# Dilated attention: score products of even and odd heads in turn, and row minima and sums in a ring of small tiles

## What was changed

The two loops of the score products change places, so that a product of an even head (rows 0 to 63) is followed by one of an odd head (rows 64 to 127). Row minima and row sums go to a tile of their own, with four slots, and are copied into the result rows once per tile of rows. The wait for the store of the result rows moves from ahead of the minima to ahead of the first write of a unit's result.

```diff
+        stat = env.sb(ctx, "row_stats", [P, 4, 2 * H1])
...
                 sp.wait_ge(pvc.h, pvc.at(u + 1))
-                sp.wait_ge(ex.h, ex.at(4 * (u + 1)))
...
             def scores(u):
...
-                for odd in range(2):
-                    for j in range(2):
+                for j in range(2):
+                    for odd in range(2):
                         pair, lo = 2 * hh + j, HD * odd
                         mm = pe.matmul(ps[2 * (u % 2) + odd][:, j * 2 * P:j * 2 * P + w * P],
...
             def minima(u):
...
-                if hh == 0 and u >= 4:
-
-                    i = (u // 2) % 2
-                    dve.wait_ge(rs[i].h, rs[i].at(16 * (u // 4)))
...
-                                                 res[:, (u // 2) % 2, H1 * HD + h:H1 * HD + h + 1]).then_inc(sm_.h, 1)
+                                                 stat[:, (u // 2) % 4, h:h + 1]).then_inc(sm_.h, 1)
...
             def keep(u):
...
+                if hh == 0 and u >= 4:
+                    i = (u // 2) % 2
+                    dve.wait_ge(rs[i].h, rs[i].at(16 * (u // 4)))
+                if hh == 1:
+                    dve.wait_ge(ex.h, ex.at(4 * (u + 1)))
+                    dve.tensor_copy(res[:, (u // 2) % 2, H1 * HD:RW], stat[:, (u // 2) % 4, :])
                 dve.tensor_copy(res[:, (u // 2) % 2, hh * 4 * HD:(hh + 1) * 4 * HD], pv[u % 2][:, 0:4 * HD]).then_inc(pvc.h, 1)
...
-                                           bias=res[:, (u // 2) % 2, H1 * HD + h:H1 * HD + h + 1], scale=-1.0,
-                                           accum_out=res[:, (u // 2) % 2, H1 * HD + H1 + h:H1 * HD + H1 + h + 1])\
+                                           bias=stat[:, (u // 2) % 4, h:h + 1], scale=-1.0,
+                                           accum_out=stat[:, (u // 2) % 4, H1 + h:H1 + h + 1])\
```

## What the kernel has to compute

```python
DILATED_PATTERNS = ((128, 1), (512, 4), (2048, 16))     # window, dilation

def dilated_attention(q, k, v, window, dilation):
    ...
    scores = jnp.einsum('bhrnqd,bhrnkd->bhrnqk', qb, kc, preferred_element_type=jnp.float32)
    ...
    scores = jnp.where(valid, scores, NEG_INF)
    m = jnp.max(scores, axis=-1, keepdims=True)
    p = jnp.exp(scores - m)
    denom = jnp.sum(p, axis=-1, keepdims=True)
    out = jnp.einsum('bhrnqk,bhrnkd->bhrnqd', p, vc.astype(jnp.float32)) / denom
    lse = (m + jnp.log(denom))[..., 0]
    return from_blocks(out), from_blocks(lse)
```

## Baseline

| | before |
|---|---|
| median of 3 runs (lowest to highest) | 5659.86 us (5658.45 to 5660.29) |
| the profiled execution's own time | 5654.59 us |
| its span | 5652.2 us |
| granted TensorE clock, mean of the span | 0.947 |
| the dilated stage's score products, first to last start | 950.3 to 1415.5 us |
| TensorE busy from 1000 to 1300 us | 98.96, 92.88 and 100.00 us of each 100 |
| VectorE busy there | 55.98, 46.97 and 48.19 us |
| ScalarE busy there | 53.64, 45.34 and 45.62 us |

### One profiled run, no edit

One profiled execution on the slowest core, in us unless ns is written; L12 is line 12 of the kernel. 1 busy time (PEld: TensorE's weight loads), 2 busy tenths in 40 slices (PEclk: granted clock), 3 DMA queues, 4 the chain that ended last, 5 costly groups with the idle time before them and its releaser, 6 DMA issues. The chain is left out here.

```text
span 5652.2 us, 67843 instructions
## 1 busy us (share of the span) xinstructions
PE 4974.5 (88%) x26717; PEld 3406.5 (60%) x26717; DVE 2412.2 (43%) x4905; ACT 1588.9 (28%) x3017; POOL 1133.0 (20%) x1207
## 2 busy tenths in 40 slices
PE   4888998999686998799999988969988899999889
PEld 2336887877334865583454476758656645544767
DVE  3230022544554465753543046334556645520554
ACT  2231101544124411222333133134111224421331
POOL 1000011000001011143775000010221428860000
PEclk8998999999897999899999999979999899999999
DMA  4001102233432000010000110330000100001112
GB/s 177 5 11 42 53 26 79 84 102 94 153 116 91 23 1 9 1 53 17 12 10 20 51 45 25 114 123 16 9 9 1 49 17 10 12 16 58 45 64 93
DMA packets 155901, 273.43 MB, mean 48 GB/s; under 512 B 12444, under 2 KB 91588, under 8 KB 154948
## 3 DMA queue, kind: packets, MB, share of 16 engines
q1 hardware_dynamic: 143204, 254.42, 13.2%
q10 hardware_dynamic: 12384, 14.68, 0.7%
HBM read 204.12 MB, written 64.95 MB: 48 GB/s over the span
## 5 line engine op out<-in xcount | busy, mean ns | idle before, releaser
L2225 POOL TENSOR_TENSOR y_t<-y_t,weight_ring 128x512 f32<-128x512 f32 x352 | 446.7, 1290 | 73.2 <-ACT weight_ring L2195 68.6
L2243 DVE TENSOR_REDUCE y_t<-ps_max 128x2 f32<-128x1024 f32 x256 | 313.4, 1224 | 331.8 <-PE ps_max L2052 331.8
L1331 DVE TENSOR_TENSOR features_low<-h_t,features_high 128x1024 fp32r<-128x1024 f32 x260 | 304.0, 1171 | 352.2 <-ACT features_high L1296 351.6
L659 PE MATMUL ps_proj<-weight_ring,h_t 128*128 128x256 f32 x2048 | 448.5, 381 | 2.7 <-PE ps_proj L659 2.2
L659 PEld LDWEIGHTS ps_proj<-weight_ring,h_t 128*128 128x128 f32 x2048 | 388.8, 191 | 57.7 <-issue 5.4
L1268 PE MATMUL ps_proj<-features_high,weights_high 128*128 128x512 f32 (+1 forms) x880 | 345.1, 392 | 59.8 <-DVE features_low L1331 30.5
L1296 ACT ACTIVATE features_high<-h_t 128x1024 fp32r<-128x1024 f32 x260 | 259.7, 1001 | 418.5 <-PE ps_proj L1268 356.6
L1268 PE MATMUL ps_proj<-features_high,weights_low 128*128 128x512 f32 (+1 forms) x880 | 339.6, 386 | 0.0
L1268 PE MATMUL ps_proj<-features_low,weights_high 128*128 128x512 f32 (+1 forms) x880 | 338.8, 385 | 0.0
L1474 PE MATMUL ps_s<-qf,kb 64*128 64x128 f32 x3456 | 251.4, 285 | 62.6 <-DVE scores_t L1642 57.3
L1453 PE MATMUL ps_f<-h_t,weight_ring 128*128 128x512 f32 (+1 forms) x640 | 290.5, 586 | 14.4 <-DVE state L1614 14.4
(11 more groups left out here) (329 smaller groups left out, 8911.0 us busy)
## 6 DMA issues: line engine op xcount, KB each, us to landing
weight_ring<-in_w_in_dram SPq DMA_DIRECT2D x40, 1024.0 KB, 5.9
weight_ring<-in_w_mod_dram SPq DMA_DIRECT2D x48, 512.0 KB, 4.0
x_rows<-h_rows SPq DMA_DIRECT2D x32, 512.0 KB, 6.4
t_rows<-t_rows SPq DMA_DIRECT2D x64, 256.0 KB, 2.7
x_res<-h_rows SPq DMA_DIRECT2D x32, 512.0 KB, 3.2
res<-result SPq DMA_DIRECT2D x48, 264.0 KB, 2.1
res_rows<-res SPq DMA_DIRECT2D x48, 264.0 KB, 3.8
h_t<-v_rows SPq DMA_DIRECT2D x3, 4096.0 KB, 14.2
```

What stands on the lines that cost most here:

```text
L659: mm = pe.matmul(ps[u % 4][:, 0:GC], hT[:, k, t * P:(t + 1) * P], w[:, k, :], start=(k == 0), stop=(k == KT - 1))
L1331: dve.tensor_tensor(self.fl[:, s % NB, :, 0:n], self.hT[:, k0:k0 + KS, c0:c0 + n], self.fh[:, s % NB, :, 0:n].bitcast(F32), ALU.subtract). ...
L2225: pool.tensor_tensor(acc[g % 2][:, kv, :], before, pT[s % 3][:, kv, :], ALU.add).then_inc(pa.h, 1)
L2243: ins = dve.tensor_reduce(part[:, g % 2, t, c, :].rearrange("p (v i) -> p v i", v=2)[:, :, i], pM[:, :, 0:n], AXX, ALU.max)
```

## Timing with the edit

About level: a run takes 0.35% less time than it did.

| | before | after |
|---|---|---|
| median, five runs each | 5659.86 us (5649.47 to 5660.83) | 5632.69 us (5625.09 to 5638.57) |
| profiled execution, its span | 5654.59, 5652.2 us | 5629.75, 5627.9 us |
| granted clock, mean of the span | 0.947 | 0.947 |
| dilated stage, first to last group of turned probabilities | 953.7 to 1420.1, 466.4 us | 956.4 to 1394.0, 437.6 us |
| of these: first, second, third pattern | 169.0, 176.9, 120.4 us | 162.9, 167.6, 107.1 us |

The ratio of the times is 0.9965, 95% interval 0.9951 to 0.9979: faster by about 20 us (12 to 28), where 76 us were forecast. The medians alone differ by 27.2 us. The stage itself became 28.8 us shorter (466.4 - 437.6).

The account below looks back on a forecast made before the run. The prediction took TensorE to bound the dilated stage. Shorter scores with 128 keys (22 us) and 256 keys (48 us) and the moved wait (6 us) summed to 76 us, so 5584 us, range 5560 to 5610.

Parts of the forecast that it names:

- the three terms: Dilated stage: 22 us from scores with 128 keys, 48 us from scores with 256 keys, 6 us from the wait.
- the 6 us for a wait: VectorE's wait for the store of result rows: one unit later, minima free of it, some 6 us back.
- the other two: Score products on TensorE: 0.53 us less for each of 42 units (22 us), 0.88 for each of 54 (48 us).
- TensorE bounds the stage, so what leaves the scores leaves the time.: Dilated stage: 256-key units take 5.80 us without idle time between groups, 2.13 us of it scores; 1.17 us with 128 keys.
- Products in alternating halves of the rows overlap: Eight score records: 0.71 us in the later, alternating stage against 1.24 here; 22 us at 128 keys, 48 at 256.
- 0.57 of their time: Ratio assumed to hold for 256-key scores: 2.20 us become 1.26; 1.38 if each product's two passes stay in sequence.
- 0.88 us for each of 54 units of 256 keys: Score products with 256 keys on TensorE: the saving taken per unit, 48 us together.
- The wait for the store is worth 6 us.: It holds VectorE for 95.3 us, little reaching TensorE; moved one unit later, some 6 us come back.
- TensorE's 14.5 us of waiting for copied probabilities: The part of VectorE's store wait taken to reach TensorE, up to 6.0 us at a time, where transfers crowd.
- VectorE and ScalarE keep up, and the added copy costs nothing.: About 2 us spare per 256-key unit, some 0.8 with 128; the 16-column copy, 48 times, lies in VectorE's idle time.

## Looking back

### Why the prediction was wrong

The direction was right and the size was not: 5584 us forecast, with a range of 5560 to 5610, and 5632.69 us measured. The direction came out right by the smallest of the three terms, the 6 us for a wait; the other two, 70 of the 76 us, were not there. The main cause of what was measured is one wait that moved: VectorE's wait for the store of the result rows no longer stands ahead of the row minima. Put back there alone, in the otherwise changed kernel, it took the time back to that of the kernel before (ratio 1.0004, interval 0.9993 to 1.0016), and the stage from 437.6 to 467.6 us, where the kernel before had 466.4.

- *TensorE bounds the stage, so what leaves the scores leaves the time.* Right: where queries and keys were read side by side (which computes scores of other tokens) and the score records of a unit fell by 1.05 us (256 keys) or 0.52 us (128 keys), units fell from 5.80 to 4.74 us and from 3.50 to 2.99 us, and the stage by 44.1 us. But TensorE had waits in the stage before, worth the 28.8 us that the change won; the units of 5.80 us that the prediction went by were the ones without them.
- *Products in alternating halves of the rows overlap, so eight score records take 0.57 of their time: 70 us of the forecast.* This step failed. The order alone, in the kernel before, gave 5647.65 us against 5647.68 (ratio 0.9998, interval 0.9986 to 1.0009). The 0.71 us of the later stage had been set against 1.24 us of the third pattern. But that stage reads its columns next to each other, and the third pattern reads every 16th token. Two things differed, the order and the distance, and the prediction credited the one that the change touches. Read side by side, the eight records of 128 keys took 0.72 us. The trace before held the control: in the first pattern, without any distance, eight records of 256 keys already took 1.07 us from start to start in the old order, and they take 1.06 us in the new. The sum had counted 0.88 us for each of 54 units of 256 keys, at the second pattern's price; 30 of these, some 26 us, are units of the first pattern.
- *What the Trainium skill states on the failed step.* The Trainium skill, TensorEngine Tiling (Array Packing), section Key Properties, says that different tiles of the array can load weights and multiply in parallel, and its section Theoretical Speedup gives up to 2x where the small dimension is at most 64. In these float32 products the order of the row halves moved nothing: 1.13 us of busy time in turn, 1.14 us not in turn. Yet in the old order too a record of 64 rows and 256 columns side by side took 134 ns from start to start (1.07 us for eight), and one of 128 rows and as many columns 242 ns (0.97 us for four). So the price of about half was there before the change; whether it comes from overlap, no run here shows.
- *The wait for the store is worth 6 us.* Right in kind and mis-sized: the stage became 28.8 us shorter in the two traces, without any of it from the scores. The prediction took TensorE's 14.5 us of waiting for copied probabilities as a bound and went below it. The larger row was that of its weight loads, 26.2 us in 30 waits, which is gone after. The chain behind it is one of order: the wait stood in VectorE's queue ahead of the minima of the next unit. ScalarE's exponentials of that unit need those minima, and behind the exponentials stood ScalarE's copy of half of the present unit's turned probabilities, which TensorE needs at once: each of the 30 loads started 0.11 to 0.12 us after that copy had ended. The prediction also had the wait move by one unit; it moved from ahead of a unit's minima to behind the minima of the two units after it. Units of 5.80 us (second pattern, 256 keys) hid the 2.1 us that a store takes (median); units of 4.74 us (first pattern) and 3.50 us (third) did not, and lost about 0.3 us each second time. A store that took 9.4 us to land, while the 4 MB of values for the third pattern were loaded, cost one unit 7 us (11.57 against 4.47 us).
- *VectorE and ScalarE keep up, and the added copy costs nothing.* Right: the copy takes 0.16 to 0.17 us, and nearly all units after are at TensorE's own pace. They kept up with units of 2.99 us too, where queries and keys were read side by side.
- *What became of the stage's 28.8 us in the total, about 20.* The rest of the program varies by more than the missing part. The second attention stage of a later layer took 489.2 us in the profiled run before and 501.1 us after, the first of its kind 442.2 and 429.3 us, with the same instructions; the granted clock went with it. The windows before and then after (from:to, length, busy times and records of PE, PEld, DVE, ACT, POOL; PEclk, DMA share, GB/s):

```profile
2631.00:3073.00 442.00, 415.81 (x2271) 219.07 (x2268) 215.15 (x214) 175.53 (x189) 345.72 (x274) 0.96 0.04 10
4543.00:5032.00 489.00, 461.67 (x2516) 230.39 (x2516) 230.50 (x238) 181.87 (x214) 336.26 (x268) 0.99 0.04 12
```

```profile
2607.00:3037.00 430.00, 403.43 (x2272) 213.46 (x2270) 215.16 (x214) 175.49 (x189) 345.67 (x274) 0.99 0.03 10
4508.00:5009.00 501.00, 473.96 (x2516) 236.09 (x2515) 230.46 (x238) 181.47 (x214) 335.78 (x268) 0.96 0.04 11
```

A stage at 0.99 of the clock in one run is at 0.96 in the other, in either direction, worth 12 or 13 us each time. In the run of the small tiles with the old order the second stage was again the long one, 499.8 against 489.3 us with the order alone. Whether the earlier stage's pace has a part in which of them is slowed is left open; the interval of the whole, 12 to 28 us, nearly reaches the stage's 28.8.

### What to carry to other kernels

Before a row of another stage serves as the price of a change, every difference between the two places has to be listed, the distance between the elements that are read among them, and the trace searched for a row that differs in one thing only. A wait for a transfer should be judged by what hangs on the work behind it in the same engine's queue, through other engines' queues too: here 95 us of idle time on VectorE, which was busy for half of the stage, cost 29 us of the stage, because the minima behind the wait held ScalarE's exponentials, and these held a copy that TensorE needed at once. The engine that a row of waits names is to be checked against the ends of the other work waited for: here the row named VectorE, and ScalarE's copy ended last each time. Moving such a wait next to the write that needs it, with small values kept in a tile of their own, took that back.

### What the runs showed of the hardware

- Reading at a distance costs TensorE about as much as twice the columns. Eight float32 records of 64 rows take 1.07 us with 256 keys side by side and 2.12 us with queries and keys every 4th token; with 128 keys they take 0.64 us side by side and 1.16 us every 16th. The weight-load records grow with it, here the load rows from 1100 to 1250 us, mostly of the second pattern (record lengths in ns, least, median, most), with the queries side by side and with the keys side by side:

```profile
L837 PEld LDWEIGHTS ps_score<-k_t,q_t x242: 182/187/206, 1099.9 to 1250.0; 64*128 64x128 f32 x121
```

```profile
L837 PEld LDWEIGHTS ps_score<-k_t,q_t x264: 183/326/329, 1101.1 to 1248.6; 64*128 64x128 f32 x132
```

- The Trainium skill, SBUF — State Buffer, section Door 1: The DMA port swizzle, states that consecutive accesses within one 16-byte line run at full bandwidth and that each access that crosses to a new line pays. The trace agrees: with a step of four float32 values, which is 16 bytes, the streamed keys alone took 1.98 us instead of 1.07.
- After the idle 6.04 us TensorE was granted 0.50 of its clock, the lower of its two levels, 1.2 GHz, from 1159.6 to 1163.3 us, and records of the same shape took 1.94 us instead of 1.00. A long wait thus cost more than its own length.
- At that lower clock the scores read at a distance took no longer. With the wait put back ahead of the minima, eight score records of 256 keys, every 4th token, took 2.12 us (from 1168.34 us) while the granted clock was 0.50, as much as at full clock; the turns just before took 1.91 us instead of 1.04. Scores read side by side did slow down: in the kernel before, eight records of 256 keys were busy for 2.09 us at 0.50 (954.71 us), against 1.14 at full clock. The window of the first of these:

```profile
1168.34:1170.46 2.12, 2.12 (x9) 1.17 (x8) 1.43 (x4) 0.00 (x0) 0.00 (x0) 0.50 0.00 0
```
